# PEER gathers on one core: dots read hn from PSUM, waits inside the gathers, a new order of the late stages, four work banks

## The chip, the cores and the metric

One core of a Trainium2 chip. The metric is the device time of one execution in microseconds; less is better. The engines are called PE (TensorE), PEld (its weight loads), DVE (VectorE), ACT (ScalarE), POOL (GpSimd) and SP (SyncE).

## The reference

One decoder layer on 1024 tokens of width 1024, all in float32. The first half mixes tokens by sliding-window attention and by chunked retention and adds the result to x. The second half, which carries the time, is PEER: each token looks up 8 heads x 16 experts in tables of 16384 rows.

```python
q = (hf @ w_query).reshape(T, PEER_HEADS, 2, PEER_HALF)
s1 = einsum('thc,kc->thk', q[:, :, 0], sub_keys_1); s2 = einsum('thc,kc->thk', q[:, :, 1], sub_keys_2)
v1, i1 = top_k(s1, 16); v2, i2 = top_k(s2, 16)
top_score, pick = top_k(v1[..., :, None] + v2[..., None, :], 16)      # over 256 candidates
gate = softmax(top_score)                                             # expert_index from i1, i2, pick
a = einsum('td,thkd->thk', xb, expert_u[expert_index])
out = einsum('thk,thkd->td', gate * gelu(a), expert_v[expert_index])
```

A final RMS norm follows. Each of the 128 x 8 x 16 pairs of a 128-token tile needs one row of 4 KB of expert_u and one of expert_v.

## The kernel before

The 1024 tokens are 8 tiles of 128, and two tiles make a group (4 groups). A group's **front** is a list of stages: EARLY (norm, projections, attention, retention, gates, output projection, second norm, and of PEER query and keys of heads 0 and 1 and top, pick, index of head 0), then LATE (for head 1 top, pick, index; for each head 2 to 7 query, keys, top, pick, index; then turnidx for both tiles). Query and keys are matmuls on PE whose results ACT drains; top, pick and index are DVE's, and pick has an exp on ACT in its middle.

A tile's PEER is 32 **u units** and 32 **v units** of four gathers each. One gather is an indirect DMA that POOL issues (L445): 128 rows of 4 KB into one of ten buffers, `rows` (RING = 10). In a u unit slot j of all 128 tokens is gathered, and DVE makes one dot of each row with hn (L1173). In a v unit each gather brings the 128 rows of one token, and PE sums them, weighted, into two PSUM banks vsum (L660). Gather n may be issued when the rows of gather n - 10 are used; the first u gather of a head also waits for its index, the first v gather of a tile for turnidx. The gathers stand in one fixed order.

`program()` writes out that order for all engines: 512 units of u and v, which alternate once v of a tile starts, 35 u units after its own first, and the stages of the fronts put between the units at fixed places by `spread`. Each engine walks the same list and does its part of each step in that order, so an engine that waits in one step holds up all that stand behind it in its own queue. EARLY of group 0 comes before the first unit. Group 0's LATE is spread over units 1 to 28 of tile 0. EARLY of group 1 goes from unit 30 of tile 0 to 24 places ahead of tile 2; of groups 2 and 3, over the 90 places there. LATE of groups 1 to 3 goes from 24 places ahead of the group's first u unit to 4 places behind it.

PE's results of the fronts go through PSUM banks `work` in turn (`bank_of`); a bank is filled again when the drain before is done (`drain_count`). Weights come in 21 chunks a group into two buffers `wbuf`, loaded by SP; a chunk's load waits until the last stage that uses the buffer's old chunk is filled (WQ0 holds query 0 and 1, WQ1 2 and 3, and so on; WQ2 follows WQ0 in its buffer, WQ3 follows WQ1).

When the 128 dots of a tile are made, ACT applies gelu, DVE multiplies by the gate, PE transposes into the PSUM bank `coefT`, and DVE copies the coefficients in four steps (`place`) into the sparse weights `zcoef` of the v matmuls.

Of the kernel before, what the change touches and what calls it, by code (L numbers as in the profile page):

```python
# [13 lines left out]
P = 128  # L14
SEQ, D = 1024, 1024
KD = D // P
GT = 2
# [36 lines left out]
HEAD_1 = [("top", None, 1), ("pick", None, 1), ("index", None, 1)]  # L54
LATE = (HEAD_1 + [(k, None, h) for h in range(2, PH) for k in ("query", "keys", "top", "pick", "index")]
# [4 lines left out]
BANKS_OF = dict(turnidx=1, norm=2, A0=1, A1=1, QR=1, KR=1, V=1, G=1, heads=2, score=4, turn=4, mix=1, rheads=2,  # L60
                rscore=2, rmix=4, retT=2, WA=1, GA=1, GR=1, WR=1, mT=2, WO=1, hT=2, query=1, keys=1)
FILLS = [(s, i) for s in STAGES for i in range(BANKS_OF.get(s[0], 0))]
FILL = {f: n for n, f in enumerate(FILLS)}
NFILL = len(FILLS)
WORKBANKS = 5
# [10 lines left out]
def places(made_in):  # L76
    order = [(s, r) for s in STAGES for r in made_in.get(s[0], ())]
    return {k: n for n, k in enumerate(order)}, len(order)


ACT_AT, NACT = places(ACT_OF)
DVE_AT, NDVE = places(DVE_OF)


# [4 lines left out]
LAG = 3  # L89
XR = 5  # L90


def program():
# [46 lines left out]


PROGRAM = program()


# [64 lines left out]
def build_block(nc, x, norm_mix, w_in, att_sinks, w_att, w_ret, w_out, norm_ffn, w_query, keys1, keys2,  # L209
                peer_u, peer_v, norm_final, const_table, rot_table, mask_table, out):  # L210
    with ExitStack() as ctx:
# [9 lines left out]
        coefT = ctx.enter_context(nc.psum_tensor("coefT", [P, 3, P], F32))  # L221
# [93 lines left out]
        coef_turned = sem("coef_turned")  # L315
        coef_placed = sem("coef_placed")
# [7 lines left out]
        def act_count(g, stage, result):  # L324

            return g * NACT + ACT_AT[(stage, result)] + 1

        def dve_count(g, stage, result):

            return g * NDVE + DVE_AT[(stage, result)] + 1  # L330

        def fill_count(g, stage, i=0):

            return g * NFILL + FILL[(stage, i)] + 1

        def bank_of(stage, i=0):

            b = FILL[(stage, i)] % WORKBANKS
            return work[b], drained[b]

        def drain_count(g, stage, i=0):


            n = FILL[(stage, i)]
            return g * len(range(n % WORKBANKS, NFILL, WORKBANKS)) + n // WORKBANKS + 1

# [61 lines left out]
        def _(pool):  # L408
# [15 lines left out]
            for n, (kind, tile, i, j) in enumerate(GATHERS):  # L424
                g, t = tile // GT, tile % GT
                slot = QN * i + j
                if kind == "u" and slot % TOPK == 0:
                    pool.wait_ge(dve_made, dve_count(g, ("index", None, slot // TOPK), "index"))
                    pool.sem_inc(passed, 1)
                elif kind == "v" and slot == 0:  # L430
                    pool.wait_ge(dve_made, dve_count(g, ("turnidx", t, 0), "idxT"))
                    pool.sem_inc(passed, 1)
                if n >= RING:
# [5 lines left out]
                    pool.sem_inc(passed, 1)  # L439
# [790 lines left out]
```

## Time and profile before

| | us |
|---|---|
| median of 3 runs | 4068.53 (4067.43 to 4083.11) |
| profiled execution | 4074.15 |
| its span, first to last instruction | 4072.4 |
| PE busy | 2232.8 (55%) |
| DVE busy | 1989.2 (49%) |
| POOL busy | 2275.1 (56%) |
| DMA: indirect gathers, share of 16 engines | 71.9% |
| DMA: weights and x | 11.9% |

No engine is busy for more than 56% of the span, and the shares are averages over stages with different limits; so the table says little, and the stages have to be read one by one. In a view of windows each row is a stretch of time, with the busy microseconds and the number of instructions of each engine, the granted clock of PE as a share of full speed, the busy share of the 16 DMA engines and the GB/s that they moved. In the timeline a row has its start, its length, the engine, line and operation, and in brackets how long the engine was idle before and what ended that.

### The profile page before, as it was taken

What the parts mean: (1) busy time and instruction counts of PE and PEld (TensorE: products, weight loads), DVE (VectorE), ACT (ScalarE), POOL (GpSimd) and SP (SyncE); (2) the same over time, 40 slices, a digit from 0 to 9 for tenths busy, and PEclk for the clock granted to TensorE, in tenths of its full rate; (3) what the DMA queues carried; (4) which work ended last, traced back from release to release, by engine and by line L of the source; (5) the groups of instructions that cost most, each with busy time, mean ns of one, the idle gap of its engine ahead of it and who ended that gap; (6) DMA issues with size and microseconds to landing.
All of it is one profiled execution on the core that took longest, in us unless ns stands there. A gap on an engine that the chain in (4) does not pass through costs nothing.

```text
span 4072.4 us, 29391 instructions
## 1 busy us (share of the span) xinstructions
PE 2232.8 (55%) x8762; PEld 983.0 (24%) x8762; DVE 1989.2 (49%) x4642; ACT 329.1 (8%) x731; POOL 2275.1 (56%) x2064
## 2 busy tenths in 40 slices
PE   8993121899653576676444566576444233223355
PEld 4543110444331233322222222232221000000010
DVE  2215776543786453433687444433687343434300
ACT  1210000120101010100001001100001000000000
POOL 0003334453566666565767566565667777776765
PEclk9996665899876788788776778798776555555566
DMA  4245556788889999799988999899998999999998
GB/s 150 98 150 206 192 196 216 286 317 311 322 318 333 360 352 366 266 369 342 354 321 320 360 353 359 303 355 356 348 327 320 347 352 352 355 346 353 347 366 320
DMA packets 384446, 1258.63 MB, mean 309 GB/s; under 512 B 34656, under 2 KB 39776, under 8 KB 384288
## 3 DMA queue, kind: packets, MB, share of 16 engines
q0 software_dynamic: 295376, 1075.19, 71.9%
q1 hardware_dynamic: 87760, 177.36, 11.9%
q10 hardware_dynamic: 1152, 4.19, 0.3%
q8 instruction: 72, 1.18, 0.1%
q14 instruction: 86, 0.70, 0.0%
HBM read 1252.42 MB, written 4.19 MB: 309 GB/s over the span
## 4 chain that ended last, share of the span: by engine, by line
PE 32%; DMA 24%; DVE 18%; issue 15%; POOL 8%; ACT 1%; POOLq 0%; DVEq 0%; ACTq 0%; SPq 0%
DMA rows<-in_peer_v,indexT 21%; PE work L459 16%; PE vsum L660 12%; DVE rows L1173 8%; POOL rows L445 8%; DMA rows<-in_peer_u,index_of 3%; PE work L624 2%; DVE vg L852 1%; PE work L453 1%; PE work L573 1%; PE work L571 1%; DVE top_i L856 1%; DVE top_i L850 1%; DVE probs L1124 1%; DVE probs L1129 1%
## 5 line engine op out<-in xcount | busy, mean ns | idle before, releaser
L445 POOL DMA_INDIRECT rows<-in_peer_u,index_of x1024 | 1148.5, 1122 | 1100.8 <-DVEq L1148 491.3
L1173 DVE CUSTOM_DVE_ANT_0 rows<-rows,retT_hn 128x1024 f32<-128x1024 f32 x1024 | 1224.7, 1224 | 845.6 <-DMA rows<-in_peer_u,index_of 816.1
L660 PE MATMUL vsum<-rows,zcoef 128*32 128x512 f32 x4096 | 789.1, 910 | 1359.0 <-DMA rows<-in_peer_v,indexT 1358.9
L445 POOL DMA_INDIRECT rows<-in_peer_v,indexT x1024 | 1119.5, 1093 | 678.5 <-PE vsum L660 403.4
L459 PE MATMUL work<-wbuf,actT 128*128 128x512 f32 (+1 forms) x1792 | 783.3, 593 | 8.5 <-issue 7.4
L660 PEld LDWEIGHTS vsum<-rows,zcoef 128*32 128x32 f32 x4096 | 157.2, 143 | 1886.5 <-issue 1885.9
L459 PEld LDWEIGHTS work<-wbuf,actT 128*128 128x128 f32 x1792 | 343.5, 196 | 446.2 <-issue 434.3
L624 PE MATMUL work<-actT,wbuf 128*128 128x256 f32 x1024 | 249.0, 405 | 1.9 <-ACTq L793 1.9
L624 PEld LDWEIGHTS work<-actT,wbuf 128*128 128x128 f32 x1024 | 207.6, 206 | 65.2 <-issue 30.8
L636 PE MATMUL work<-keyT,pqT 128*128 128x128 f32 x256 | 42.6, 317 | 239.8 <-ACTq L798 239.8
L459 PE MATMUL work<-wbuf,retT_hn 128*128 128x512 f32 x256 | 113.3, 599 | 0.0
L636 PEld LDWEIGHTS work<-keyT,pqT 128*128 128x128 f32 x256 | 35.9, 217 | 254.8 <-ACTq L798 250.6
L1064 DVE TENSOR_TENSOR qa<-work,qa 128x512 f32<-128x512 f32 x16 | 11.1, 692 | 166.5 <-PE work L459 166.5
L1173 DVE DVE_READ_ACCUMULATOR2_ANT dots<- 128x1 f32 x1024 | 84.4, 82 | 0.0
L1194 DVE TENSOR_TENSOR xh<-xh,vsum 128x512 f32<-128x512 f32 x8 | 5.5, 688 | 141.3 <-PE vsum L660 141.3
L1074 DVE TENSOR_TENSOR xh<-work,xh 128x512 f32<-128x512 f32 x16 | 11.1, 691 | 129.0 <-PE work L459 129.0
L453 PE MATMUL work<-const,retT_hn 128*128 128x128 f32 x128 | 25.2, 362 | 83.0 <-ACT retT_hn L715 66.0
L459 PEld LDWEIGHTS work<-wbuf,retT_hn 128*128 128x128 f32 x256 | 48.5, 192 | 67.2 <-issue 67.2
L696 ACT ACTIVATE vg<-work 128x512 f32<-128x512 f32 x64 | 38.2, 597 | 308.1 <-PE work L459 248.2
L459 PE MATMUL work<-wbuf,attT 128*128 128x512 f32 x128 | 62.5, 633 | 0.0
L1188 DVE COPY zcoef<-coefT 128x32 f32<-128x32 f32 x64 | 9.9, 206 | 103.0 <-PE vsum L660 88.9
L805 ACT ACTIVATE expg<-expg 128x32 f32<-128x32 f32 x32 | 7.3, 229 | 642.2 <-DVEq L1109 642.2
(159 smaller groups left out, 1503.1 us busy)
## 6 DMA issues: line engine op xcount, KB each, us to landing
wbuf<-in_w_in SPq DMA_DIRECT2D x44, 2048.0 KB, 13.9
wbuf<-in_peer_w_query SPq DMA_DIRECT2D x16, 2048.0 KB, 16.8
wbuf<-in_w_ret_branch SPq DMA_DIRECT2D x8, 2048.0 KB, 11.0
wbuf<-in_w_out SPq DMA_DIRECT2D x8, 2048.0 KB, 15.2
rows<-in_peer_u,index_of POOLq DMA_INDIRECT x1024, 6.4
rows<-in_peer_v,indexT POOLq DMA_INDIRECT x1024, 6.3
wbuf<-in_w_att_branch SPq DMA_DIRECT2D x4, 2048.0 KB, 12.8
xh<-in_x SPq DMA_DIRECT2D x8, 512.0 KB, 10.4
```

Source lines behind the costliest of these rows:

```text
L445: pool.indirect_dma_start(rows[:, n % RING], None, table, bass.IndirectOffsetOnAxis(ap=places, axis=0),).then_inc(row_landed[n % RING], 16)
L453: return pe.transpose(dst, src, ident)
L459: last = pe.matmul(bank[:, 0:cw], lhs[:, k], weights[:, k, c0:c0 + cw], start=(k == 0), stop=(k == steps - 1))
L571: pe.matmul(bank[:, p * P:(p + 1) * P], causal[:, c * 4 + p], v_r[:, t, h * RV:(h + 1) * RV], start=True, stop=False)
L573: last = pe.matmul(bank[:, p * P:(p + 1) * P], rqwT[c * 64:c * 64 + 64, p], state[c * 64:c * 64 + 64, p], start=False, stop=True)
L624: last = pe.matmul(bank[:, half * 256:(half + 1) * 256], w[:, k, c0:c0 + P], actT[:, k], start=(k == 0), stop=(k == KD - 1))
L636: last = pe.matmul(bank[:, i * P:(i + 1) * P], pqT[:, half, tt * P:(tt + 1) * P], keyT[:, half], start=True, stop=True)
L660: last = pe.matmul(vsum[half][32 * j:32 * j + 32, :], zcoef[:, j, i % 16], rows[:, n % RING, half * CW:(half + 1) * CW], start=(i == 0), s ...
L850: ins = dve.max_index(place[:, 0:8], top[:, 0:8], values)
L852: ins = dve.match_replace(values, top[:, 0:8], values, LOWEST)
L856: ins = dve.max_index(place[:, 8:16], top[:, 8:16], values)
L1173: dve.tensor_tensor_reduce(out=rows[:, n % RING], in0=rows[:, n % RING], in1=hn(a), scale=1.0, scalar=0.0, op0=ALU.mult, op1=ALU.add, accu ...
```

## The change

- A PSUM tensor `hn_now` of two banks holds hn of the tile whose dots are being made; ACT copies it there between the last dot of a tile and the first of the next (step "load"), and the dots read it in place of hn in SBUF.
- The two banks come from `coefT`, which goes, and from `work`, which has four banks left. The coefficients' transpose takes a work bank like any other fill; ACT drains it into `dots`, and `place` clears the old half of the diagonal and copies from `dots`.
- In POOL's loop the `sem_inc` instructions that carried the waits go; the waits then stand in the gathers themselves.
- LATE has query and keys of heads 2 to 7 first, then top, pick and index of heads 1 to 7, then turnidx, for every group. In group 0 the twelve query and keys stages all follow the first unit and the other 23 are spread over units 0 to 21.
- EARLY of group 1 begins behind unit 25 of tile 0.
- Counts of fills and results are numbered along the program, not per group; that changes no order.

```diff
-HEAD_1 = [("top", None, 1), ("pick", None, 1), ("index", None, 1)]
-LATE = (HEAD_1 + [(k, None, h) for h in range(2, PH) for k in ("query", "keys", "top", "pick", "index")]
+LATE = ([(k, None, h) for h in range(2, PH) for k in ("query", "keys")]
+        + [(k, None, h) for h in range(1, PH) for k in ("top", "pick", "index")]
         + [("turnidx", t, 0) for t in range(GT)])
...
-WORKBANKS = 5
+WORKBANKS = 4
...
+FIRST_1 = 25
...
-    spread(LATE, 0, 1, NU - 3)
+    spread(LATE[:12], 0, 0, 1)
+    spread(LATE[12:], 0, 0, 22)
     for g in range(1, GROUPS):
         first, end = at[("u", 2 * g - 2, 0)], at[("u", 2 * g, 0)]
-        spread(EARLY, g, first + (NU - 2 if g == 1 else 12), end - 24)
+        spread(EARLY, g, first + (FIRST_1 if g == 1 else 12), end - 24)
         spread(LATE, g, end - 24, end + 4)
-    out = [("front", 0, s) for s in EARLY]
+    out = [("front", 0, s) for s in EARLY] + [("load", 0, 0)]
...
             if i == NU - 1:
+                if tile + 1 < TILES:
+                    out.append(("load", tile + 1, 0))
                 out.append(("gelu", tile, 0))
...
-        coefT = ctx.enter_context(nc.psum_tensor("coefT", [P, 3, P], F32))
+        hn_now = ctx.enter_context(nc.psum_tensor("hn_now", [P, D], F32))
...
                     pool.wait_ge(dve_made, dve_count(g, ("index", None, slot // TOPK), "index"))
-                    pool.sem_inc(passed, 1)
...
                         pool.wait_ge(used_dve, tile_m * SLOTS + QN * i_m + j_m + 1)
-                    pool.sem_inc(passed, 1)
...
                 elif kind == "coef":
+                    g, stage = a // GT, ("coef", a, 0)
+                    bank, free = bank_of(g, stage)
                     pe.wait_ge(coef_made, a + 1)
-                    pe.wait_ge(coef_placed, 4 * a)
-                    turn(coefT[:, 1], dots[:, a % 2]).then_inc(coef_turned, 1)
+                    pe.wait_ge(free, drain_count(g, stage))
+                    turn(bank[:, 0:P], dots[:, a % 2]).then_inc(filled, 1)
...
+                elif kind == "coef":
+                    g, stage = a // GT, ("coef", a, 0)
+                    bank, free = bank_of(g, stage)
+                    act.wait_ge(filled, fill_count(g, stage))
+                    act.activation(dots[:, a % 2], bank[:, 0:P], ACT.Copy).then_inc(coef_turned, 1)
+                    act.wait_ge(coef_turned, a + 1)
+                    act.sem_inc(free, 1)
+                elif kind == "load":
+                    act.wait_ge(dve_made, dve_count(a // GT, ("norm2", a % GT, 0), "hn"))
+                    if a:
+                        act.wait_ge(used_dve, a * SLOTS)
+                    act.activation(hn_now[:], hn(a), ACT.Copy).then_inc(hn_loaded, 1)
...
-                    if b == 0 and a >= 2:
-                        dve.wait_ge(coef_turned, a - 1)
+                    if b == 0:
+                        dve.wait_ge(hn_loaded, a + 1)
...
-                        dve.tensor_tensor_reduce(out=rows[:, n % RING], in0=rows[:, n % RING], in1=hn(a),
+                        dve.tensor_tensor_reduce(out=rows[:, n % RING], in0=rows[:, n % RING], in1=hn_now[:],
...
-                    both = coefT[:, 1 - low:3 - low].rearrange("p x (j i) -> p x j i", j=4)
-                    for x in range(2):
-                        ins = dve.tensor_copy(zdiag[:, :, at + 16 * x:at + 16 * x + 33 * 7 + 1:33],
-                                              both[:, x, :, 8 * b:8 * b + 8])
-                    ins.then_inc(coef_placed, 1)
+                    at, new, old = 33 * 8 * (b % 2), 16 * (b // 2), 16 * (1 - b // 2)
+                    coefs = dots[:, a % 2].rearrange("p (j i) -> p j i", j=4)
+                    dve.memset(zdiag[:, :, at + old:at + old + 33 * 7 + 1:33], 0.0)
+                    dve.tensor_copy(zdiag[:, :, at + new:at + new + 33 * 7 + 1:33],
+                                    coefs[:, :, 8 * b:8 * b + 8]).then_inc(coef_placed, 1)
```

## Rows read from the trace of the kernel before

**Rows 1.** Windows by stage; busy us (x) of PE, PEld, DVE, ACT, POOL; clock; DMA
```profile
0.00:342.40 342.40, 304.75 (x956) 163.95 (x956) 78.35 (x188) 63.52 (x146) 10.36 (x20) 0.98 0.37 131
342.40:689.00 346.60, 53.39 (x210) 45.10 (x210) 254.01 (x685) 10.75 (x24) 147.51 (x126) 0.57 0.58 208
689.00:1070.00 381.00, 338.28 (x1195) 167.31 (x1195) 168.91 (x340) 61.08 (x142) 175.56 (x154) 0.93 0.84 304
1070.00:1270.00 200.00, 101.49 (x469) 53.99 (x465) 174.63 (x567) 12.47 (x24) 126.39 (x110) 0.70 0.88 318
1270.00:2001.00 731.00, 453.77 (x1725) 193.92 (x1725) 325.00 (x613) 71.44 (x161) 449.64 (x403) 0.78 0.93 345
...
2920.00:3112.00 192.00, 99.34 (x465) 53.77 (x465) 169.24 (x544) 11.65 (x22) 124.89 (x110) 0.72 0.88 315
3112.00:3880.00 768.00, 231.15 (x1052) 44.92 (x1052) 319.76 (x543) 12.80 (x24) 551.33 (x513) 0.58 0.96 350
```

**Rows 2.** Waits, 342.4 to 689 us: us in total, times, longest
```profile
DVE rows L1173 <- DMA rows<-in_peer_u,index_of: 82.5, 52, 8.4
```

**Rows 3.** Timeline, VectorE in the late stages of group 3: start, us, what
```profile
3013.88 0.87 DVE L848 MAX8 top_v<-vg 128x8 f32<-128x128 f32 x4 [4.14 <-ACTq L802]
...
3019.78 0.76 DVE L1099 TENSOR_TENSOR vg<-top_v 128x256 f32<-128x256 f32 x2
...
3025.86 1.23 DVE L1173 CUSTOM_DVE_ANT_0 rows<-rows,retT_hn 128x1024 f32<-128x1024 f32 x1 [0.19 <-DVE expg L1106]
...
3030.45 0.18 DVE L1117 TENSOR_SCALAR part<-pick_i 128x32 uint32<-128x32 uint32 x1
...
3035.72 1.23 DVE L1173 CUSTOM_DVE_ANT_0 rows<-rows,retT_hn 128x1024 f32<-128x1024 f32 x1 [0.19 <-DVE gate_of L1145]
```

**Rows 4.** Lines, VectorE, 2920 to 3112 us: busy, mean ns, idle before
```profile
L1173 DVE CUSTOM_DVE_ANT_0 rows<-rows,retT_hn 128x1024 f32<-128x1024 f32 x56 | 65.5, 1224 | 2.7 <-DVE gate_of L1145 1.4 <-DVE expg L1106 1.3
```

**Rows 5.** Lines, 3900 to 4060 us, after the last dot
```profile
L445 POOL DMA_INDIRECT rows<-in_peer_v,indexT x109 | 102.4, 940 | 54.1 <-issue 31.1 <-PE vsum L660 23.0
```

**Rows 6.** Windows of 10 us in the front of group 2, the fastest
```profile
1560.00:1570.00 10.00, 8.75 (x45) 3.99 (x45) 2.47 (x4) 1.81 (x4) 6.92 (x9) 1.00 1.02 413
```

**Rows 7.** Timeline, two turns of the ring in the mixed tail
```profile
3399.21 3.64 PE L660 MATMUL vsum<-rows,zcoef 128*32 128x512 f32 x16 [8.37 <-DMA rows<-in_peer_v,indexT]
...
3403.42 1.22 DVE L1173 CUSTOM_DVE_ANT_0 rows<-rows,retT_hn 128x1024 f32<-128x1024 f32 x1
3403.68 1.78 POOL L445 DMA_INDIRECT rows<-in_peer_v,indexT  x1 [0.92 <-PE vsum L660]
...
3411.65 3.29 PE L660 MATMUL vsum<-rows,zcoef 128*32 128x512 f32 x16 [8.80 <-DMA rows<-in_peer_v,indexT]
...
3415.78 0.94 POOL L445 DMA_INDIRECT rows<-in_peer_v,indexT  x1 [0.57 <-issue]
...
3423.49 1.93 PE L660 MATMUL vsum<-rows,zcoef 128*32 128x512 f32 x8 [8.54 <-DMA rows<-in_peer_v,indexT]
```

**Rows 8.** Lines, whole span: busy us, mean ns, idle before
```profile
L1064 DVE TENSOR_TENSOR qa<-work,qa 128x512 f32<-128x512 f32 x16 | 11.1, 692 | 166.5 <-PE work L459 166.5
L1059 DVE TENSOR_TENSOR qk_m<-qk_m,qa 128x512 f32<-128x512 f32 x16 | 11.1, 692 | 87.0 <-ACTq L782 87.0
L785 ACT ACTIVATE retT_hn<-xh 128x1024 f32<-128x1024 f32 x8 | 8.5, 1056 | 102.1 <-DVEq L1077 102.1
```

**Rows 9.** Timeline, keys stages of two heads following each other, group 0
```profile
318.16 1.16 PE L636 MATMUL work<-keyT,pqT 128*128 128x128 f32 x8 [0.81 <-ACTq L798]
...
327.09 1.16 PE L636 MATMUL work<-keyT,pqT 128*128 128x128 f32 x8 [0.86 <-ACTq L798]
```

**Rows 10.** Waits, 0 to 342.4 us
```profile
DVE small L1024 <- ACT small L763: 22.7, 2, 12.0
```

**Rows 11.** DMA issues: KB each, median us to landing
```profile
wbuf<-in_peer_w_query SPq DMA_DIRECT2D x16, 2048.0 KB, 16.8
...
wbuf<-in_w_in SPq DMA_DIRECT2D x4, 1024.0 KB, 30.1
```

More of the change, by code:

```diff
@@ L142, with stages_in_order, places @@
 PROGRAM = program()
+def stages_in_order():
+    return [(a, b) if kind == "front" else (a // GT, ("coef", a, 0)) for kind, a, b in PROGRAM if kind in ("front", "coef")]
+def places(made_in):
+    order = [(g, s, r) for g, s in stages_in_order() for r in made_in.get(s[0], ())]
+    return {k: n for n, k in enumerate(order)}
+FILL = {f: n for n, f in enumerate((g, s, i) for g, s in stages_in_order() for i in range(BANKS_OF.get(s[0], 0)))}
+ACT_AT = places(ACT_OF)
+DVE_AT = places(DVE_OF)
 def gathers():
@@ L472, in front @@
                     for i in range(2):
-                        bank, free = bank_of(stage, i)
+                        bank, free = bank_of(g, stage, i)
                         pe.wait_ge(free, drain_count(g, stage, i))
@@ L490, in front @@
                     pe.wait_ge(dve_made, dve_count(g, ("A0", t, 0), "q"))
-                    bank, free = bank_of(stage, 0)
+                    bank, free = bank_of(g, stage, 0)
                     pe.wait_ge(free, drain_count(g, stage, 0))
@@ L505, in front @@
                         c, p0 = i // 2, 2 * (i % 2)
-                        bank, free = bank_of(stage, i)
+                        bank, free = bank_of(g, stage, i)
                         pe.wait_ge(free, drain_count(g, stage, i))
@@ L514, in front @@
                     for i in range(4):
-                        bank, free = bank_of(stage, i)
+                        bank, free = bank_of(g, stage, i)
                         pe.wait_ge(free, drain_count(g, stage, i))
@@ L550, in front @@
                     for c in range(2):
-                        bank, free = bank_of(stage, c)
+                        bank, free = bank_of(g, stage, c)
                         pe.wait_ge(free, drain_count(g, stage, c))
@@ L576, in front @@
                     for i in range(2):
-                        bank, free = bank_of(stage, 2 + i)
+                        bank, free = bank_of(g, stage, 2 + i)
                         pe.wait_ge(free, drain_count(g, stage, 2 + i))
@@ L591, in front @@
                     for i in range(2):
-                        bank, free = bank_of(stage, i)
+                        bank, free = bank_of(g, stage, i)
                         pe.wait_ge(free, drain_count(g, stage, i))
@@ L618, in front @@
                     pe.wait_ge(landed, chunk_count(g, f"WQ{n // 2}"))
-                    bank, free = bank_of(stage)
+                    bank, free = bank_of(g, stage)
                     pe.wait_ge(free, drain_count(g, stage))
@@ L630, in front @@
                         pe.wait_ge(keys_kept, 1)
-                    bank, free = bank_of(stage)
+                    bank, free = bank_of(g, stage)
                     pe.wait_ge(free, drain_count(g, stage))
@@ L693, in drain_to @@
                 act.wait_ge(filled, fill_count(g, stage, i))
-                bank, free = bank_of(stage, i)
+                bank, free = bank_of(g, stage, i)
                 src = bank[:, :] if view is None else view(bank)
@@ L897, in front @@
                     dve.wait_ge(filled, fill_count(g, stage))
-                    bank, free = bank_of(stage)
+                    bank, free = bank_of(g, stage)
                     src = bank[:, :].rearrange("p (c h d) -> p c h d", c=2, h=4)
@@ L920, in front @@
                     dve.wait_ge(filled, fill_count(g, stage))
-                    bank, free = bank_of(stage)
+                    bank, free = bank_of(g, stage)
                     s = bank[:, 0:P].rearrange("p (h d) -> p h d", h=KVH)
@@ L942, in front @@
                     dve.wait_ge(filled, fill_count(g, stage))
-                    bank, free = bank_of(stage)
+                    bank, free = bank_of(g, stage)
                     c0 = 0 if kind == "QR" else 512
@@ L967, in front @@
                         dve.wait_ge(filled, fill_count(g, stage, i))
-                        bank, free = bank_of(stage, i)
+                        bank, free = bank_of(g, stage, i)
                         dve.scalar_tensor_tensor(
@@ L1042, in front @@
                         dve.wait_ge(filled, fill_count(g, stage, 2 + i))
-                        bank, free = bank_of(stage, 2 + i)
+                        bank, free = bank_of(g, stage, 2 + i)
                         for c in range(2):
@@ L1071, in front @@
                     dve.wait_ge(filled, fill_count(g, stage))
-                    bank, free = bank_of(stage)
+                    bank, free = bank_of(g, stage)
                     hcol = xh[:, (g * GT + t) % XR, n * CW:(n + 1) * CW]
```

71 lines of the change are left out of this document (29 added, 42 removed).

## The prediction

> **What bounds the kernel now.** I read the windows by stage first [rows 1]. They fall into four kinds. (a) The front of group 0, to 342 us: PE is busy 305 of 342 us and no gather can start. (b) The dots of tile 0, 342 to 689 us: DMA works at 0.58, DVE at 0.73, PE stands almost still. (c) The rest, where gathers run: the front of group 1 is PE's (338 of 381 us), the fronts of groups 2 and 3 (alike; the first is shown) have PE at 0.62 and DMA at 0.93, the last mixed stretch has DMA at 0.96. (d) Between them lie the late stages of groups 1, 2 and 3 (200 us for the first, 192 for the last, the second between them), where DMA falls to 0.88. Stage edges are found by counting dots (4 to a unit) and vsum matmuls (16 to a unit) against PROGRAM.
>
> In (b) 31 units take 346.6 us, some 45 us a head of four units; DVE waits 82.5 us in all for rows whose index it has only just made [rows 2]. In (d) it is DVE alone: its 56 dots waited 2.7 us in total and never for a row [rows 4], and the work adds up to the stretch. One head costs top 5.90 + pick 6.08 + index 5.27 = 17.25 us and a unit of four dots 4.59 us [rows 3]; 14 units (64), 7 heads (121) and two turnidx (2) make 187 of the stretch's 192. In (c) DMA is not full although it looks so: for 10 us it moves 413 GB/s at share 1.02 [rows 6], 1.27 us for a gather of 512 KB, against 345 to 350 in the long stretches [rows 1]. What paces the last mixed stretch is a loop through the ten-row ring: PE ends a v unit, POOL issues the two gathers that waited for it, they land, PE starts the next v unit. Two turns of it stand in [rows 7]: 12.44 us where the first of the two gathers began during a dot and took 1.78 us, 11.84 us where it met no dot and took 0.94. The mean is 12.0 us (768 us, 64 units v).
>
> **Part by part.** The sum is made against the profiled execution, 4074.15 us for a span of 4072.4; it lies 5.6 us above the median of 4068.53, which I take off at the end.
>
> *Dots read hn_now in PSUM.* Now each gather that meets a dot is stretched. In the mixed tail POOL is busy 551.3 us with 513 gathers; at 0.94 each they would take 482, so 69 us is stretch, 1.1 us per loop of 8 gathers, and in the fronts 71 us for 403 [rows 1]. After the last dot the mean is 0.94 [rows 5]. Rows and hn are both in SBUF, and the trace holds no gather beside a dot with an operand in PSUM; so the removal is bounded by nothing and by all of it, and I take all, since gathers beside single-input DVE work (the MAX8 and FIND_INDEX8 of a head) keep 0.94. The Trainium skill says in "SBUF — State Buffer", section "Who interferes with whom", that a VectorE instruction with two SBUF inputs contends with a GpSimd instruction that reads SBUF; the trace agrees with 1.78 against 0.94. The same section infers that tensor_tensor does not hold up descriptor generation; here the measurement decides, and what that rule would give is rival 4.
>
> Does a dot get slower? Products of 512 elements take 692 ns with an operand in PSUM (L1064) and 692 without (L1059) [rows 8]: I take 0. The Trainium skill, "VectorE: DVE Perf Modes", section "The TRN2 errata — SBUF-src ops pay a fixed extra latency per instruction", has 120 cycles fixed from PSUM against 58 from SBUF, which would be 65 ns per dot, and by it the sum would be 13 us higher (50 units in which DVE sets the pace); that is a milder rival 5. The rows speak against it.
>
> *Waits in the gathers.* The sem_inc goes; between two gathers that wait for nothing stand 0.30 us. Its part of that is between 0 and 0.30; I take 0.1, since the gather's own dispatch must be in the 0.30 too. Two gathers lie in the ring loop, so 0.2 us a turn.
>
> Both together: mixed tail 64 turns. By the two turns of [rows 7] the stretch is worth 0.60, but only some turns have it on the loop; 0.4 + 0.2 = 0.6 per turn makes **-38** (bounds -10 to -58). Fronts of groups 2 and 3, 50 turns of 14.6 us each: there PE and DVE front work is also in the loop, so I take a little less, 0.56: **-56** for both (0 to -110). After the last dot only the sem_inc: **-3**.
>
> *Tile 0 (stretch b).* All query and keys stages of heads 2 to 7 move ahead of top 1, and 23 stages follow the first 22 units; the front of group 1 begins after unit 25, not 30. Now DVE reaches that front 346.4 us after the first dot (342.4 to 688.8). Then: 26 units x 4.59 = 119; 7 heads x 17.25 = 121; first rows arriving 3; turnidx 2.5; units 22 to 25 a little short of rows 4.5. One new wait: ScalarE works in order, so exp of pick 1 now stands behind the drains of keys 2 to 7. PE needs 8.93 us a head [rows 9], six from 327 end at about 382, drained at 384; DVE would have index 1 at 376, so it waits 9 us (0 to 30, if WQ2 or WQ3 lands late). Sum 259, **-87** (-65 to -98). Head 1's rows are then covered by unit 3 and top 2 (10.5 us against 7 for issue and landing), later heads by more. Of what the moved stages issue, SP gets the last WQ buffers free earlier, which brings x and the next weights forward into a stretch with DMA to spare.
>
> *Front of group 1.* The same PE work, 338 us of 381, with 20 more gathers (26 us of DMA at 1.3) beside it, at 0.84: PE stays the bound, **+3** (0 to 15).
>
> *Four work banks.* After rmix (four fills) PE now runs one more projection while ScalarE and DVE work on the result; with four banks that projection waits for them. DVE's wait in that chain was 22.7 us for both tiles in group 0 [rows 10]; bound 0 to 23 a group where PE is the bound. I take **+5** for group 0, **+5** for group 1, **+2** each for groups 2 and 3, where PE has 38% free; with that cover gone it would be 5.
>
> *Late stages of groups 1 to 3.* LATE is one list for all groups, so they change too: 12 query and keys stages take the first 10 of 28 positions, the 23 of DVE the other 18. DVE, the bound, now idles at first: in ten positions PE has six heads (54 at full clock, 61 as clocked there) and five v units (10 to 18), DVE five units (23), DMA 40 gathers (52) and two weight loads (10). DVE runs about a unit ahead of PE, so top 1 starts at some 60 (52 to 72) after the first unit. Then 7 x 17.25 + 8 x 4.59 + 2.5 = 160. Now it is 185 (the 187 less the first unit, with the 2.7 of waits); 60 + 160 against that is +35 each, **+105** (+78 to +141). Behind query and keys on PE stand the v units, and POOL waits for those.
>
> *hn_now is loaded by ScalarE,* 1.06 us a copy [rows 8], between the last dot of a tile and the first of the next, at seven edges, behind front drains in ScalarE's order: 1.5 to 5 us each, half of it under the ring: **+6** (0 to 25). The coef transpose gains a hop (ScalarE drain, then one memset and one copy for two copies): two v units lie before it is needed, 0; without that cover 1 us a tile.
>
> Sum: 5 - 87 + 3 + 5 + 105 + 6 - 56 + 4 - 38 - 3 = -56, so 4018 for this execution and **4013** beside the median.
>
> **Rivals.** 1. *More gain*: the fronts shed their loop waits twice as much (-110) and top 1 starts at 52 (-24): 3935. For it, 413 GB/s; against it, PE and DVE front work in the loop. 2. *Level*: PE's and DVE's phases in the late stages don't overlap, 73 + 165 against 185, +53 each, +54 on the sum: 4067. 3. *Slower*: query 6 waits for WQ3, whose buffer frees only when query 3 is done, and the v units behind it on PE stand too. A 2 MB load takes 16.8 us in the median and one of 1 MB 30.1 [rows 11]; at 30 to 40 PE stands 10 us, +63 each, +84: 4097. It decides from about 60 a group: 3 x 60 = 180 against the 161 that the other terms bring, over the bound of 20. 4. *The stretch of gathers is not lifted* (the change doesn't do what it says): no operand in SBUF less makes a difference; the gain of the loops falls to the sem_inc, 164 turns x 0.2 = 33 of 97: 4077. That is what the inferred rule of the skill would give. 5. *Slower dots*: an operand over two banks is handled as two products of 512, 2 x 0.692 = 1.38 us against 1.22 [rows 4, 8]; 0.16 x the 200 dots of the 50 units in which DVE sets the pace (26 in tile 0, 8 in each late stretch) is +32: 4045. Against it, the equal rows of 512.
>
> **How the numbers follow.** Forecast (within some 35 us of 4013) 0.50; rival 1 0.12; rival 2 0.14; rival 3 0.12; rival 4 0.08; rival 5 0.04. The range 3945 to 4105 leaves out the lower half of rival 1, the upper third of rival 3, and the far ends of the unknown costs, as the copies' 25. Half a per cent, 20 us, is about what a measurement of this kernel can tell from no change: below 4048 counts as faster (forecast nearly all, rivals 1 and 5): 0.63; 4048 to 4089 the same (rivals 2 and 4, an edge of the forecast): 0.20; above 0.17.
>
> **What would show it.** Gathers at 0.94 beside dots, and under 0.30 between them; dots at 1.22; DVE at the front of group 1 near 607 us, the end of that front near 995; late stages of groups 1 to 3 near 220 us with DVE waiting for rows in their first 60; a turn of the mixed tail at 11.4 us. The forecast falls if the late stages take over 240 us, if gathers still take 1.8 us beside dots, or if DVE waits long at index 1 or at the first dot of a tile.

## The result and the profile after

The changed kernel takes 3920.10 us (median of four runs, 3916.75 to 3929.97) against 4067.98 of the kernel before beside it (4061.53 to 4083.11): a ratio of 0.9646, interval 0.9619 to 0.9672, which is 148 us less. That is faster, as forecast, but 93 us below the predicted 4013 and below the end of its range at 3945. The profiled execution took 3917.81 us for a span of 3915.9, so the span lost 156 us.

The windows by stage of the kernel after, with the columns of [rows 1], cut where its own dots and vsum matmuls end a stage; of the three late stages and the two later fronts one is shown whole, and the late stage of group 3 in its two halves:

```profile
0.00:350.40 350.40, 316.17 (x987) 170.86 (x988) 78.05 (x187) 65.55 (x149) 10.51 (x20) 0.97 0.37 128
350.40:603.00 252.60, 36.28 (x181) 30.38 (x179) 225.98 (x643) 10.19 (x21) 105.58 (x109) 0.58 0.70 248
603.00:1001.50 398.50, 337.90 (x1196) 165.51 (x1196) 189.21 (x373) 61.84 (x143) 165.03 (x171) 0.92 0.84 314
1001.50:1222.70 221.20, 94.17 (x465) 51.06 (x465) 175.53 (x566) 13.18 (x25) 105.41 (x109) 0.68 0.78 287
1222.70:1908.70 686.00, 450.78 (x1726) 189.63 (x1726) 324.99 (x621) 72.59 (x163) 385.33 (x404) 0.81 0.97 370
...
2811.10:2873.60 62.50, 54.42 (x293) 41.96 (x291) 32.56 (x57) 5.97 (x10) 38.48 (x40) 0.99 1.00 386
2873.60:3025.40 151.80, 37.12 (x177) 8.65 (x175) 136.99 (x487) 6.98 (x14) 67.68 (x70) 0.57 0.67 236
3025.40:3727.40 702.00, 229.44 (x1044) 44.68 (x1044) 318.06 (x541) 11.40 (x21) 480.47 (x510) 0.59 1.00 381
3727.40:3915.90 188.50, 101.10 (x512) 19.99 (x512) 5.90 (x14) 5.35 (x13) 116.46 (x124) 0.66 0.94 356
```

Against the same stages before, from the ends of the same dots and vsum matmuls:

| stage | before | after | difference | predicted |
|---|---|---|---|---|
| front of group 0, to the first dot | 342.4 | 350.4 | +8 | +5 |
| tile 0, to the front of group 1 (31 units before, 26 after) | 346.5 | 252.7 | -94 | -87 |
| front of group 1 | 381.5 | 398.4 | +17 | +8 |
| late stages of groups 1, 2, 3 | 199.2, 193.2, 192.4 | 221.2, 215.8, 214.3 | +66 | +105 |
| fronts of groups 2, 3 | 731.9, 725.1 | 686.0, 686.7 | -84 | -52 |
| mixed tail | 763.4 | 702.0 | -61 | -38 |
| v units of the last tile, to the end | 196.8 | 188.5 | -8 | -3 |
| hn_now copies (in the stages above) | | | 0 | +6 |
| sum | | | -156 | -56 |

The mixed tail is counted to the last v unit of the tile before the last, 23 us behind the last dot; the prediction's -3 was given from the last dot on.

POOL is busy 480 us with 510 gathers in the mixed tail, 0.94 us each, where it was 551 with 513 [rows 1]. DMA there now has the share 1.00 at 381 GB/s for 700 us. Once gathers run, DMA idles most in tile 0 (share 0.70), in the front of group 1 (0.84) and in the second part of a late stage (0.67), in which DVE is busy 137 of 152 us: one late stage is now a PE half at DMA 1.00 and a DVE half at 0.67.

Lines of the mixed tail of the kernel after (busy us, mean ns, idle before): dots and the two kinds of gathers.

```profile
L1183 DVE CUSTOM_DVE_ANT_0 rows<-rows,hn_now 128x1024 f32<-128x1024 f32 x250 | 304.5, 1221 | 349.5 <-DMA rows<-in_peer_u,index_of 342.4 <-DVE indexT L1165 0.3
L443 POOL DMA_INDIRECT rows<-in_peer_v,indexT x265 | 250.0, 943 | 146.6 <-PE vsum L658 84.8 <-issue 61.8
L443 POOL DMA_INDIRECT rows<-in_peer_u,index_of x245 | 231.0, 943 | 75.2 <-issue 73.7 <-DVE dots L1183 1.5
```

Timeline of the kernel after: the edge of a tile, and two turns of the ring (they answer to [rows 7]).

```profile
3348.54 1.22 DVE L1183 CUSTOM_DVE_ANT_0 rows<-rows,hn_now 128x1024 f32<-128x1024 f32 x1
...
3349.87 1.03 ACT L825 ACTIVATE hn_now<-retT_hn 128x1024 f32<-128x1024 f32 x1 [304.03 <-DVE dots L1183]
...
3356.04 1.22 DVE L1183 CUSTOM_DVE_ANT_0 rows<-rows,hn_now 128x1024 f32<-128x1024 f32 x1 [6.27 <-DMA rows<-in_peer_u,index_of]
...
3402.44 0.94 POOL L443 DMA_INDIRECT rows<-in_peer_v,indexT  x1 [1.03 <-PE vsum L658]
3402.54 1.22 DVE L1183 CUSTOM_DVE_ANT_0 rows<-rows,hn_now 128x1024 f32<-128x1024 f32 x1 [0.21 <-DMA rows<-in_peer_u,index_of]
...
3410.42 3.64 PE L658 MATMUL vsum<-rows,zcoef 128*32 128x512 f32 x16 [8.28 <-DMA rows<-in_peer_v,indexT]
...
3414.35 0.94 POOL L443 DMA_INDIRECT rows<-in_peer_v,indexT  x1 [2.10 <-PE vsum L658]
...
3421.90 3.64 PE L658 MATMUL vsum<-rows,zcoef 128*32 128x512 f32 x16 [7.84 <-DMA rows<-in_peer_v,indexT]
```

The gather at 3402.44 meets the dot at 3402.54 and still takes 0.94; the one at 3403.68 before met one and took 1.78 [rows 7]. PE ends at 3410.42 + 3.64 = 3414.06 and the gather that waited for it starts at 3414.35, 0.29 us later; before, PE ended at 3402.85 and the gather started at 3403.68, 0.83 later. In the mixed tail the gap is 0.83 to 0.88 in 59 of 60 such turns before and 0.29 to 0.30 in all 60 after. The copy into hn_now starts 0.1 us after the last dot and is done five microseconds before the rows of the next tile land.

### The profile page after: what moved, and what is told of

It reads as the page before. It is cut to its first block, busy times and chain, and to the rows that moved or that the text cites. A ratio compares the mean times of both kernels' runs of the same rounds, so it can differ in the third digit from the quotient of the medians.

```text
span 3915.9 us, 27382 instructions
## 1 busy us (share of the span) xinstructions
PE 2204.0 (56%) x8762; PEld 964.8 (25%) x8762; DVE 1981.4 (51%) x4640; ACT 338.6 (9%) x746; POOL 1966.9 (50%) x2064
## 4 chain that ended last, share of the span: by engine, by line
PE 38%; DMA 27%; DVE 20%; POOL 8%; issue 6%; ACT 1%; DVEq 0%; POOLq 0%; ACTq 0%; SPq 0%
DMA rows<-in_peer_v,indexT 25%; PE work L457 19%; PE vsum L658 14%; POOL rows L443 8%; DVE rows L1183 7%; PE work L622 2%; DVE vg L864 1%; DMA rows<-in_peer_u,index_of 1%; PE work L451 1%; DVE probs L1136 1%; DVE probs L1141 1%; DVE sel L1145 1%; DVE top_i L868 1%; DVE top_i L862 1%; PE work L571 1%
## 5 line engine op out<-in xcount | busy, mean ns | idle before, releaser
L1183 DVE CUSTOM_DVE_ANT_0 rows<-rows,hn_now 128x1024 f32<-128x1024 f32 x1024 | 1218.1, 1220 | 712.3 <-DMA rows<-in_peer_u,index_of 678.7
L443 POOL DMA_INDIRECT rows<-in_peer_u,index_of x1024 | 969.6, 947 | 1162.4 <-DVE dots L1183 539.6
L658 PE MATMUL vsum<-rows,zcoef 128*32 128x512 f32 x4096 | 776.5, 896 | 1229.3 <-DMA rows<-in_peer_v,indexT 1229.0
L443 POOL DMA_INDIRECT rows<-in_peer_v,indexT x1024 | 990.2, 967 | 770.9 <-PE vsum L658 517.3
L622 PE MATMUL work<-actT,wbuf 128*128 128x256 f32 x1024 | 232.2, 386 | 2.1 <-ACTq L793 2.1
L622 PEld LDWEIGHTS work<-actT,wbuf 128*128 128x128 f32 x1024 | 195.3, 193 | 43.2 <-issue 14.5
L1071 DVE TENSOR_TENSOR qk_m<-qk_m,qa 128x512 f32<-128x512 f32 x16 | 11.1, 693 | 98.9 <-ACTq L782 98.9
```

The costliest lines, as they stand in the source:

```text
L443: pool.indirect_dma_start(rows[:, n % RING], None, table, bass.IndirectOffsetOnAxis(ap=places, axis=0),).then_inc(row_landed[n % RING], 16)
L622: last = pe.matmul(bank[:, half * 256:(half + 1) * 256], w[:, k, c0:c0 + P], actT[:, k], start=(k == 0), stop=(k == KD - 1))
L658: last = pe.matmul(vsum[half][32 * j:32 * j + 32, :], zcoef[:, j, i % 16], rows[:, n % RING, half * CW:(half + 1) * CW], start=(i == 0), s ...
L1183: dve.tensor_tensor_reduce(out=rows[:, n % RING], in0=rows[:, n % RING], in1=hn_now[:], scale=1.0, scalar=0.0, op0=ALU.mult, op1=ALU.add, ...
```

## The experiments

Ratios are to the kernel before on the same chip, with their 95% intervals; a time without more is a median.

### The waits alone put back

The changed kernel with the three separate instructions that carried POOL's waits.

```diff
                     pool.wait_ge(dve_made, dve_count(g, ("index", None, slot // TOPK), "index"))
+                    pool.sem_inc(passed, 1)
...
                         pool.wait_ge(used_dve, tile_m * SLOTS + QN * i_m + j_m + 1)
+                    pool.sem_inc(passed, 1)
```

> The changed kernel with POOL's sem_inc instructions back behind its waits; all else as changed. Theory A (a wait that stands ahead of the gather costs some 0.53 us each time POOL is woken, because in the trace the gather follows PE's release by 0.83 us before and 0.30 after; between gathers that don't wait nothing changes): one wake lies in each turn of the ring loop, so 64 turns of the mixed tail +34, 100 turns of the two fronts +30 to +50, 16 after the last dot +8: 3990 to 4015 us, the wake back at 0.83. Theory B (the prediction's size, 0.1 us per gather, and the lock is worth more than thought): 180 turns x 0.2 = +36: about 3955.

Measured: 3999.58 us, ratio 0.9845 (0.9828 to 0.9862), as theory A had it. Timeline of this kernel in its mixed tail:

```profile
3503.03 3.50 PE L661 MATMUL vsum<-rows,zcoef 128*32 128x512 f32 x16 [8.24 <-DMA rows<-in_peer_v,indexT]
...
3507.37 0.94 POOL L446 DMA_INDIRECT rows<-in_peer_v,indexT  x1 [2.11 <-PE vsum L661]
3508.61 0.94 POOL L446 DMA_INDIRECT rows<-in_peer_v,indexT  x1 [0.30 <-issue]
3514.69 3.64 PE L661 MATMUL vsum<-rows,zcoef 128*32 128x512 f32 x16 [8.16 <-DMA rows<-in_peer_v,indexT]
```

PE ends at 3506.53, the gather starts at 3507.37: the 0.84 is back. The gather right behind it, which waits for nothing, follows after 0.30 with the extra instruction as without it. So the instruction costs nothing between gathers that run free and 0.54 where POOL stands waiting and is woken. In this kernel the waits are worth 80 us.

### The dots alone put back to SBUF

The changed kernel, its copies into hn_now and its waits in the gathers kept; only the dots read hn from SBUF.

```diff
-                        act.wait_ge(hn_loaded, tile - 2 * GT + 1)
+                        act.wait_ge(used_dve, (tile - 2 * GT + 1) * SLOTS)
...
-                        dve.tensor_tensor_reduce(out=rows[:, n % RING], in0=rows[:, n % RING], in1=hn_now[:],
+                        dve.tensor_tensor_reduce(out=rows[:, n % RING], in0=rows[:, n % RING], in1=hn(a),
```

> The changed kernel with the dots reading hn from SBUF again; the copy into PSUM and its waits stay, so only the place of the second operand differs. Theory A: gathers that meet a dot take up to 2 us again; that is worth what the loops gained beyond the wake, 0.43 x 64 in the mixed tail and 0.31 x 100 in the fronts, about +58: 3975 us. Theory B (lock worth most of the gain): +110 or more: 4030. Rival: gathers are not stretched, and the time stays at 3920.

Measured: 4051.92 us, ratio 0.9967 (0.9953 to 0.9981), far above theory A's 3975 and within theory B (110 or more): the operand in PSUM is worth 132 us in the changed kernel. Lines of its mixed tail:

```profile
L443 POOL DMA_INDIRECT rows<-in_peer_v,indexT x266 | 305.4, 1148 | 134.4 <-PE vsum L658 69.2 <-issue 65.2
L443 POOL DMA_INDIRECT rows<-in_peer_u,index_of x245 | 237.3, 968 | 74.7 <-issue 74.7
```

The gathers of v are back at 1148 ns and those of u hardly move (968 against 943): it is the v gathers, issued when PE frees their rows, that run into dots.

### The waits alone moved, in the kernel before

```diff
-                    pool.sem_inc(passed, 1)
```

> The kernel before with only the sem_inc instructions of POOL taken out, so that the waits stand in the gathers. Theory A: one wake of 0.53 us less per ring turn: tail -34, fronts -30 to -50, after the last dot -8: about 3980 us. Theory B: 0.2 a turn, -36: about 4032.

Measured: 4005.39 us, ratio 0.9870 (0.9844 to 0.9896), 56 us less, between the two expectations. The same edit is worth 56 here and 80 beside the dots that read PSUM. The window of its mixed tail, 23 us shorter than the 763.4 before:

```profile
3077.00:3817.00 740.00, 229.95 (x1044) 44.62 (x1044) 318.48 (x539) 9.82 (x18) 538.77 (x510) 0.59 0.97 362
```

### Both undone

The changed kernel with both edits above: its order and its four banks, without the two cures (so the operand in PSUM and the waits in the gathers are called from here on).

```diff
+                    pool.sem_inc(passed, 1)
...
-                        dve.tensor_tensor_reduce(out=rows[:, n % RING], in0=rows[:, n % RING], in1=hn_now[:],
+                        dve.tensor_tensor_reduce(out=rows[:, n % RING], in0=rows[:, n % RING], in1=hn(a),
```

> The changed kernel with both the dots on hn in SBUF and the sem_inc instructions back; the order of the stages, the copy and the four banks stay. It closes the square: with the sem_inc alone 4000, with SBUF alone 4052, with neither 3920. Theory (the two waits lie in a row on the loop, but while dots hold gathers up a late wake is partly spent waiting for a dot that would have held the gather anyway, so together they are worth more than each alone): the sum of parts by the trace, 4064 - 77 (group 0) + 82 (late order) + 7 (banks) = 4076 us, so the lock is worth 76 with slow wakes and 132 with fast ones. Rival (independent terms): 3920 + 80 + 132 = 4132.

Measured: 4089.37 us, ratio 1.0056 (1.0037 to 1.0074). It lies between theory (4076) and rival (4132), nearer the theory. So the new order, the banks and the copies by themselves cost 0.56%; all of the gain is made by the two cures. (In this kernel's trace tile 0 brings 91 us; the late stages take 83, the front of group 1 24 and that of group 0 9.) The four corners:

| | waits in their own instruction | waits in the gathers |
|---|---|---|
| hn in SBUF | 4089 | 4052 (-37) |
| hn in PSUM | 4000 (-90) | 3920 (-169) |

The two together bring 42 us more than 90 + 37; by the intervals of the four runs that is good to some 16 us. The windows of the front of group 2 and of the mixed tail, and for both undone the first part of the last late stage between them, show where (the profiled executions of this kernel and of the one with hn in SBUF lie 8 and 10 us above their medians). Both undone:

```profile
1240.00:1966.00 726.00, 451.84 (x1726) 188.80 (x1726) 325.65 (x621) 72.61 (x163) 442.41 (x403) 0.79 0.94 349
...
2919.20:2985.90 66.70, 56.22 (x295) 42.63 (x295) 33.14 (x57) 5.97 (x10) 46.93 (x40) 0.97 0.98 367
...
3138.00:3901.00 763.00, 233.38 (x1048) 44.76 (x1044) 318.45 (x539) 11.40 (x21) 538.89 (x511) 0.57 0.96 352
```

Hn in SBUF, the waits in the gathers:

```profile
1233.00:1953.00 720.00, 454.08 (x1729) 191.15 (x1725) 325.08 (x621) 72.62 (x163) 455.42 (x403) 0.79 0.94 352
...
3121.00:3873.00 752.00, 232.22 (x1044) 44.76 (x1044) 318.66 (x542) 11.40 (x21) 542.70 (x511) 0.58 0.96 356
```

Hn in PSUM, the waits in their own instruction:

```profile
1230.00:1928.00 698.00, 447.71 (x1725) 186.60 (x1725) 322.29 (x615) 72.57 (x163) 380.88 (x402) 0.81 0.96 363
...
3062.00:3803.00 741.00, 233.73 (x1044) 45.00 (x1044) 317.62 (x542) 11.40 (x21) 479.56 (x511) 0.58 0.97 362
```

In the tail PSUM alone takes 763 to 741, the waits alone 763 to 752, and both together to 702: 22 and 11 against 61. In the fronts of groups 2 and 3 together, from the ends of the same vsum matmuls, PSUM alone takes off 56, the waits alone 8, and both 85. The means of the last 60 turns of the ring in the tail of the four kernels (us from one v unit's start to the next; parts of it) say which part of a turn makes the difference. "Last gather" holds the 0.30 before it; the last three turns, behind the last u unit, are 5 to 7 us long, and their gathers, which don't wait for PE, are left out of the second column.

| | turn | PE's end to gather, over 0.30 | third gather of v | last gather of v | landing |
|---|---|---|---|---|---|
| both undone | 11.65 | 0.54 | 1.32 | 1.30 | 4.92 |
| PSUM alone | 11.33 | 0.55 | 0.94 | 1.24 | 5.03 |
| waits alone | 11.47 | 0.08 | 1.39 | 1.33 | 5.12 |
| both | 10.74 | 0.01 | 0.94 | 1.24 | 5.01 |

The two cures together are worth 0.41 us a turn more than their sum (0.32 + 0.18 against 0.91), 26 us in 64 turns. About half, 0.22, is in the landing, which grows by 0.11 and 0.20 with one cure and by 0.09 with both; the rest is spread over the other parts, none over 0.1. That says where it lies, not why. How large the surplus is depends on the pair: in the order and banks of the kernel before, the waits alone took 23 off the tail and not 11, which would leave 16 us in place of 28.

### The old late order for groups 1 to 3

The changed kernel; only the LATE list of groups 1 to 3 is that of before.

```diff
+LATE_1 = ([(k, None, 1) for k in ("top", "pick", "index")]
+          + [(k, None, h) for h in range(2, PH) for k in ("query", "keys", "top", "pick", "index")]
+          + [("turnidx", t, 0) for t in range(GT)])
...
-        spread(LATE, g, end - 24, end + 4)
+        spread(LATE_1, g, end - 24, end + 4)
```

> The changed kernel with the old order of the late stages in groups 1 to 3 (query, keys, top, pick, index head by head); group 0 keeps the new one. Theory: the new order costs 22 us in each of the three groups (from 24 places ahead of the tile to 4 behind), so -66: 3854 us, with these stretches at some 193 us. Rival: the faster loop makes the old order wait too, and DVE, no longer alone the bound, shares with DMA: back by 30 or less: 3890 or above.

Measured: 3837.69 us, ratio 0.9446 (0.9431 to 0.9462), 82 us less than the changed kernel, more than the 66 expected: the new order costs 27 us in each late stage. Windows of its front of group 3 and late stage of group 3, then the dots in that stage from 2770 us on:

```profile
2070.00:2754.00 684.00, 446.86 (x1729) 187.66 (x1725) 324.96 (x623) 72.56 (x163) 383.82 (x404) 0.81 0.97 371
2754.00:2941.00 187.00, 99.96 (x465) 53.68 (x465) 168.76 (x543) 12.95 (x24) 109.29 (x110) 0.73 0.87 320
```
```profile
L1186 DVE CUSTOM_DVE_ANT_0 rows<-rows,hn_now 128x1024 f32<-128x1024 f32 x52 | 60.4, 1218 | 2.5 <-DVE expg L1121 1.3 <-DVE gate_of L1160 1.2
```

The front is as in the changed kernel (684 against 687). The late stage is at 187 and again DVE's, whose dots waited 2.5 us in all, as in [rows 4].

### The old order for group 0 as well

On top of the last one.

```diff
-FIRST_1 = 25
+FIRST_1 = NU - 2
...
-    spread(LATE[:12], 0, 0, 1)
-    spread(LATE[12:], 0, 0, 22)
+    spread(LATE_1, 0, 1, NU - 3)
```

> As the run with the old order of the late stages in groups 1 to 3, and with group 0's part undone too (old order over units 1 to 28, front of group 1 from unit 30): the whole order is that of the kernel before, and of the change the dots from PSUM, the waits in the gathers and the four banks remain. Theory: group 0's part gave 94 us ahead of the front of group 1 and lost 17 in it, so 3838 + 77 = 3915 us. Rival: with gathers that wake sooner the old order of tile 0 loses less; +50: 3888.

Measured: 3894.40 us, ratio 0.9582 (0.9539 to 0.9626), 57 us more than with the new order there; the rival was nearer. Windows of tile 0 and of the front of group 1:

```profile
349.00:678.00 329.00, 54.82 (x210) 46.13 (x210) 253.05 (x685) 10.74 (x24) 118.20 (x127) 0.58 0.58 219
678.00:1064.00 386.00, 337.55 (x1195) 166.84 (x1195) 168.11 (x338) 62.65 (x144) 146.85 (x153) 0.93 0.82 303
```

The old order in tile 0 takes 329 us here, 17 less than before, so the two cures help it too (with the waits alone moved and five banks it took 336), and the new order brings 76 there. In the front of group 1, 13 of that is handed back: 386 us, where the kernel with the new order takes 399 from unit 25 on with five more units beside the same work of PE.

### Four banks in the kernel before

```diff
-WORKBANKS = 5
+WORKBANKS = 4
```

> The kernel before with four work banks in place of five and nothing else. Theory: the banks are what the front of group 0 lost (8 us) and part of what the front of group 1 lost (up to 17, of which 3 are the five more units), with 2 to 5 in each of the other fronts: +20 to +30, 4082 to 4092 us, all of it in the fronts. Rival: the front of group 1 lost its 17 us to the added units, and the banks cost 8 in group 0 alone: 4070.

Measured: 4070.75 us, ratio 1.0018 (0.9998 to 1.0038), the rival's 4070; the whole is no clear change. The windows of the fronts of groups 0 and 1:

```profile
0.00:350.90 350.90, 310.30 (x956) 165.55 (x956) 78.36 (x188) 63.44 (x146) 10.36 (x20) 0.97 0.37 128
...
692.60:1073.70 381.10, 336.39 (x1195) 165.95 (x1195) 167.96 (x337) 61.41 (x142) 174.48 (x155) 0.93 0.84 306
```

The bank costs 8.5 us in the front of group 0, which has no dots to hide it, and nothing in that of group 1 (381.1 here, 381.5 before). So the +17 there after the change is not the banks'.

### Late stages over a longer stretch

If DVE sets a late stage's pace and DMA that of everything else, the front's DVE work belongs under more gathers. With the old late order, LATE of groups 2 and 3 begins 40 places ahead of the group, not 24, and EARLY ends there.

```diff
-        spread(EARLY, g, first + (FIRST_1 if g == 1 else 12), end - 24)
-        spread(LATE_1, g, end - 24, end + 4)
+        late = end - (24 if g == 1 else 40)
+        spread(EARLY, g, first + (FIRST_1 if g == 1 else 12), late)
+        spread(LATE_1, g, late, end + 4)
```

> As the run with the old late order in groups 1 to 3, with the late stages of groups 2 and 3 spread over 44 positions (from 40 places ahead of the tile) in place of 28, and their fronts over 74 in place of 90. Theory: in 28 positions DVE needs 187 us where the gathers need 154 at 381 GB/s; over 44 DVE needs 22 units x 4.59 + 121 = 222 and the gathers 242, so DVE no longer sets the end, and the fronts have PE and DVE to spare: -20 to -29 in each of the two groups: 3780 to 3798 us. Rival: the fronts, already at 0.97 of DMA and now with a denser PE, give it all back: 3838.

Measured: 3780.52 us, ratio 0.9306 (0.9267 to 0.9345), at the lower end of the theory. Windows of a front and its late stage:

```profile
2045.00:2649.00 604.00, 424.23 (x1600) 186.28 (x1603) 288.74 (x568) 69.89 (x161) 326.57 (x343) 0.84 0.96 367
2649.00:2891.00 242.00, 120.20 (x594) 56.37 (x586) 202.33 (x593) 12.95 (x24) 163.75 (x170) 0.69 0.99 376
```

Front and late stage together are 846 us where they were 684 + 187 = 871. The late stage now runs at a DMA share of 0.99, so it has gone from DVE's pace to that of the gathers.

Two more steps in this direction: the front of group 1 behind unit 22, then the late stages from 52 places ahead.

```diff
-FIRST_1 = 25
+FIRST_1 = 22
```

> The same as the wide spread, and the front of group 1 from unit 22 in place of 25. Theory: that front is bound by PE, so it ends 3 units x 4.9 = 15 us earlier, less some us for the more gathers in it: -8 to -15 against the run with the wide spread alone. Rival: the front's first chain (norm, transposes) waits on DVE, which is busy with index and dots until unit 21 in either case: 0.

Measured: 3768.41 us, ratio 0.9268 (0.9233 to 0.9303), 12 less, as the theory had it; the intervals overlap, the single times of the two kernels don't.

```diff
-        late = end - (24 if g == 1 else 40)
+        late = end - (24 if g == 1 else 52)
```

> As the run with the wide spread and the front of group 1 from unit 22, with the late stages of groups 2 and 3 from 52 places ahead in place of 40. Theory: from 40 on DMA is the bound in late stages and fronts alike, so only bytes count and nothing moves: within 8 of 3768 us. Rival: 40 still leaves DVE as the bound at the edges: -10 to -15; or the fronts, now over 62 positions, become PE's: +10.

Measured: 3761.88 us, ratio 0.9238 (0.9206 to 0.9271), 6.5 less, with intervals that overlap: no clear change, as the theory had it. This is the fastest of all: 7.6% under the kernel before and 4.0% under the changed one.

## Why the prediction was right and wrong

**The sign was right, and every stage moved in the direction given for it;** the sizes were not. Faster stood at 0.63. The 100 us between -56 and -156 are made up of late stages 39, fronts 32, tail 23, tile 0 7, the copies 6 and the end 5, less 9 in the front of group 1 and 3 in that of group 0.

**The step that failed is the price of the loops:** 0.2 us a turn for the waits and 0.4 (0.36 in the fronts) for the stretch, two terms that were added up to 97 us. The four corners give 169 for the pair: 37 for the waits alone, 90 for the operand alone, and 42 that come only with both.

The price of the waits had the wrong row: "Its part of that is between 0 and 0.30; I take 0.1 ... so 0.2 us a turn". It was bounded by the gap between gathers that wait for nothing, and that gap stays 0.30 with the instruction and without it. What the instruction costs is paid when POOL is woken: the gather then starts 0.84 and not 0.30 us after PE's end, once in a turn of the ring. The waits of POOL in the mixed tail of the kernel after (line and what it waited for; us in total, times, longest) show one per turn, 63 in 64 turns:

```profile
POOL rows L443 <- PE vsum L658: 84.8, 63, 2.7
```

The rows for a better bound stood in [rows 7]: PE ends at 3402.85, the gather starts at 3403.68. The trace shows nothing else in those 0.83 us than POOL's own way from the release to the gather, so the bound for what could go was 0.83 a turn and not 0.30 a gather. Measured in whole kernels the waits are worth 37, 56 or 80 us, by what else is cured; the prediction had 33 (164 turns x 0.2). That 33 lies near the 37 is luck: with the waits alone moved, the wake in the tail falls by 0.46 a turn, but the landing grows by 0.20 and the two gathers by 0.10 (table above), and 0.18 of it is left. With 0.53 in place of 0.2, beside the 0.4 for the stretch, the tail would have come to 64 x 0.93 = 60 less, where 61 were measured, and the two fronts to 100 x 0.93 = 93 less, where 84 were; that is worked out afterwards, and the square shows that the terms don't simply add.

**The stretch of gathers** goes where it was said to go, all of it: the 714 gathers of the kernel after that begin during a dot take 0.94 us in the mean and 0.95 at most. In the loop it is worth more than was taken: by the means of the last 60 turns the third gather of v falls from 1.40 to 0.94 and the last from 1.30 to 1.24, 0.52 a turn against 0.4. With the wake's 0.53, less 0.1 by which the landing grows, the loop's turn falls by 0.96 (11.70 to 10.74), where 0.6 was predicted. Only 37 gathers over 1.2 us are left in the whole trace, 406 before, and they lie beside other DVE operations that read two tensors in SBUF: 18 beside the index stages' products, the others beside norms and attention. In the fronts "a little less, 0.56" a turn was 0.84: the front work of PE and DVE that was to take part of the gain took little of it. There it is the operand that brings more than its share: 56 us alone, where 36 stood, and the waits alone 8, where 20 stood.

**The two cures don't add up.** The prediction added them. Each alone in the tail is near its term (22 against 64 x 0.4 = 26, 11 against 64 x 0.2 = 13), and the two together bring 61 where 38 stood. Half of what the two bring beyond their sum lies in the landing of the gathers; its cause stays open. A kernel in which POOL's wake is varied in steps could show more; it wasn't tried.

**Late stages: mechanism right, two sizes off.** They are a first part with PE's stages and a second of DVE's, as worked out, at +22 each against +35, and +27 against the old order in the same kernel. In the last one the ten places after the first unit took 54 us where 60 were taken (52 to 72). DVE's part took the 160 that stood: from top 1 at 2873.6 to the end of the second turnidx at 3033.6. What was off beside the first part is the stretch before, "now it is 185": by the same two ends it took 191 (2928.0 to 3118.7). The 185 hold DVE's work and the waits of its dots; DVE also waited there for ScalarE's drains of the keys, 7.7 us in all (before, 2920 to 3112 us):

```profile
DVE top_v L848 <- ACTq L802: 7.7, 3, 4.1
```

So "it is DVE alone" was not quite so; that the work came to 187 of 192 hid it, as head 7's last stage and the turnidx in that sum lie behind the stretch's end at 3112. In the second part after the change this wait is gone. The first part is DMA's (share 1.00 at 386 GB/s, with PE busy 54 of 62.5 us), the third of the prices named for it (52 + 10); with both cures undone the same part takes 66.7 us at 367 GB/s, so some 4 of its 6 us are the gathers' gain, counted for the fronts and the tail and not here. Rivals 2 and 3 fall: no second phase on top of the first, no stop of PE for WQ3.

**Tile 0** was worked out nearly to the number: 253 us against 259. The new wait for exp behind the drains of the keys is there, 8.3 us where 9 was said. Waits of the kernel after, 350 to 604 us:

```profile
DVE small L1153 <- ACT expg L805: 8.3, 1, 8.3
DVE rows L1183 <- DMA rows<-in_peer_u,index_of: 6.8, 4, 4.7
```

DVE's wait for rows falls from 82.5 us [rows 2] to 6.8.

**Front of group 1:** +17 where 8 was taken. The banks' +5 was not there, as four banks in the kernel before showed. The five units more, taken at +3 (0 to 15), cost 13; "PE stays the bound" holds, yet it waits more. The last 4 to 5 us are there with the old order for group 0 too (386 against 381.5) and stay open. **Banks in group 0:** +8.5, with 5 taken and 23 as the bound. In the fronts of groups 2 and 3 they cost nothing that shows: the kernel before took 727 and 725 us there with four banks, 732 and 725 with five.

**The copies** cost nothing: DVE waits 6.27 us from a tile's last dot to the next one's first at the edge shown and 6.25 before, as the rows of the next tile come later than the copy by five microseconds. At all seven edges the copy is done at least 5.1 us before the next dot, so the +6 is covered.

**Rival 4** (no stretch lifted) and **rival 5** (slower dots) fall by single rows: gathers beside dots 940 ns, dots 1221 against 1224 [rows 4]. The Trainium skill, "SBUF — State Buffer", section "Who interferes with whom", infers that tensor_tensor does not hold up descriptor generation. The runs speak against it for these gathers: beside dots with both operands in SBUF, 1148 against 943 ns and 132 us of the whole; and in the kernel after the 19 gathers that begin during a plain TENSOR_TENSOR of the index stages take 1.77 us in the mean. The fixed 120 cycles for PSUM and 58 for SBUF that the Trainium skill gives in "VectorE: DVE Perf Modes", section "The TRN2 errata — SBUF-src ops pay a fixed extra latency per instruction", do not show in these dots. **Rival 1** (3935) was nearest: it gave the fronts -110, where -84 came, and let top 1 start at 52, where 54 came; the tail's gain was not in it.

## What to carry to other kernels

Price an instruction that carries a wait where its engine is woken, from the release to the next thing done, and not from the gaps in which it runs free. Where two small costs sit in the same loop, test both cures together and apart, as the sum of the two is no forecast of both. And when a loop is cured and DMA comes to its share of 1.00, look again at where DMA still idles: here the old late order, spread wider, and an earlier front of group 1 brought 158 us more (3920 to 3762), 82 of them by giving up the new late order in groups 1 to 3; that is as much as the whole change.

## What was not expected of the hardware

POOL took 0.83 us from PE's release to a gather whose wait stood in an instruction of its own, and 0.30 with the wait in the gather, while back-to-back gathers stood 0.30 apart in both. One of two DVE operands moved from SBUF to PSUM took a gather beside it from up to 1.99 back to 0.94 us, and the dot itself stayed at 1.22. And the gathers ran at 381 GB/s for 700 us at a share of 1.00, which [rows 6] had shown only for ten microseconds (413).
